# A hybrid attention layer on eight cores: the keys projected by token instead of by channel

**Profile.** How to read it: one execution, slowest core, us unless ns; L and a number is a source line. 1 busy time by engine, 2 the same in 40 slices (tenths; PEclk the granted TensorE clock), 3 DMA queues, 4 the chain that set the end, 5 groups by cost and what they waited for, 6 DMA issues and landing times.

```text
span 170.2 us, 2111 instructions; the slowest of 8 cores (168.8 to 170.3 us)
## 1 busy us (share of the span) xinstructions
PE 151.2 (89%) x709; PEld 121.2 (71%) x709; DVE 137.0 (80%) x215; ACT 102.8 (60%) x168; POOL 42.4 (25%) x40
## 2 busy tenths in 40 slices
PE   6499999999999968999999899979999999879800
PEld 5276788888878745888888688858787888557800
DVE  1276796499997999895899698599999999998651
ACT  4375890840994326757783476395559696548551
POOL 4000000208006928000008413635080000003460
PEclk9999999999999997899999999999999999999985
DMA  2899795247679051748749437553746984540002
GB/s 86 217 324 342 199 317 177 116 140 189 227 213 287 15 194 60 239 135 246 232 145 289 189 114 260 143 203 137 228 151 213 269 264 163 209 123 0 0 0 62
DMA packets 10889, 30.28 MB, mean 178 GB/s; under 512 B 1792, under 2 KB 3072, under 8 KB 10880
## 3 DMA queue, kind: packets, MB, share of 16 engines
q1 hardware_dynamic: 10880, 30.16, 56.3%
HBM read 29.89 MB, written 0.26 MB: 177 GB/s over the span
## 4 chain that ended last, share of the span: by engine, by line
PE 49%; DVE 24%; DMA 6%; POOL 5%; ACT 5%; issue 4%; SPq 4%; POOLq 0%; ACTq 0%; DVEq 0%
DVE ring L921 7%; DMA raw<-in_w_all 6%; PE ow L348 4%; PE ow L349 4%; PE vb L336 3%; PE vb L337 3%; PE vb L338 3%; PE ow L319 2%; SPq L244 2%; PE ow L321 2%; PE ow L320 2%; DVE usplit L921 2%; DVE arena L930 2%; DVE vsplit L974 2%; PE tr L402 1%
## 5 line engine op out<-in xcount | busy, mean ns | idle before, releaser
L921 DVE TENSOR_TENSOR ring<-raw,ring 128x1024 fp32r<-128x1024 f32 x44 | 62.3, 1437 | 3.3 <-ACT ring L637 3.1
L637 ACT ACTIVATE ring<-raw 128x1024 fp32r<-128x1024 f32 x44 | 45.1, 1051 | 5.0 <-DMA raw<-in_w_all 5.0
L1305 POOL TENSOR_TENSOR arena<-arena,rope_r 128x512 f32<-128x512 f32 x8 | 12.7, 1591 | 47.0 <-DVE arena L931 47.0
L1306 POOL TENSOR_TENSOR arena<-arena 128x512 f32<-128x512 f32 x8 | 16.5, 2061 | 0.6
L348 PE MATMUL ow<-ring,uown 128*128 128x512 f32 x40 | 15.9, 397 | 0.8 <-DVE uown L1026 0.8
L349 PE MATMUL ow<-ring,uown 128*128 128x512 f32 x40 | 15.6, 390 | 0.0
L299 PE MATMUL kb<-usplit,ring 128*128 128x512 f32 x48 | 13.3, 440 | 2.6 <-ACT usplit L790 2.6
L299 PEld LDWEIGHTS kb<-usplit,ring 128*128 128x128 f32 x48 | 10.0, 216 | 6.2 <-issue 4.0
L336 PE MATMUL vb<-ring,usplit 128*128 128x512 f32 x32 | 13.6, 424 | 0.1
L338 PE MATMUL vb<-ring,usplit 128*128 128x512 f32 x32 | 12.8, 399 | 0.0
L337 PE MATMUL vb<-ring,usplit 128*128 128x512 f32 x32 | 12.7, 398 | 0.0
(11 more groups left out here) (217 smaller groups left out, 388.6 us busy)
## 6 DMA issues: line engine op xcount, KB each, us to landing
raw<-in_w_all SPq DMA_DIRECT2D x48, 512.0 KB, 4.3
arena<-in_x_t SPq DMA_DIRECT2D x8, 256.0 KB, 7.3
raw<-in_w_all SPq DMA_DIRECT2D x2, 256.0 KB, 6.1
rope_r<-in_rope SPq DMA_DIRECT2D x1, 512.0 KB, 9.2
raw<-in_w_all SPq DMA_DIRECT2D x1, 384.0 KB, 9.4
mask<-in_mask_in SPq DMA_DIRECT2D x1, 256.0 KB, 5.2
rope_r<-in_x_own SPq DMA_DIRECT2D x1, 256.0 KB, 6.5
arena<-in_g_final SPq DMA_DIRECT2D x1, 256.0 KB, 4.9
```

The costliest lines, as they stand in the source:

```text
L637: A(split_slot(j)[0], raw[:, j % RAW, :], ACT.Copy).then_inc(w_hi, 1)
L921: V_.tensor_tensor(lo, raw[:, j % RAW, :], hi.bitcast(f32), ALU.subtract).then_inc(w_lo, 1)
L1305: link(G.tensor_tensor(shuf[:, u % 2, :], shuf[:, u % 2, :], rope_r[:, 1, :], ALU.mult))
L1306: G.tensor_tensor(rot[:, u % 2, :], rot[:, u % 2, :], shuf[:, u % 2, :], ALU.add).then_inc(roped, 1)
```

**Old kernel.**

| | before |
|---|---|
| runs, us | 173.83, 173.81, 172.65 (median 173.81) |
| profiled execution, slowest core's span, us | 170.3 (page: 170.2) |
| all cores' spans, us | 168.8 to 170.3 |
| TensorE busy / weight load busy | 151.2 (89%) / 121.2 (71%) |
| VectorE busy | 137.0 (80%) |
| ScalarE / GpSimd busy | 102.8 (60%) / 42.4 (25%) |
| DMA | 30.28 MB, mean 178 GB/s |

**Task.**

```
u = rmsnorm(h, g_mix[i]);  proj = einsum('bsd,de->bse', u, w_in[i])
mq, mk, mv, dq, dk, dv, z = split(proj)
m_out = moba_attention(mq, mk, mv)            # softmax(q k^T / 8) v, rope on q and k
d_out = rmsnorm((softmax_1 - lam * softmax_2) v, g_subln) * (1 - lambda_init)
y = concat([m_out, d_out]) * silu(z);         h = h + y @ w_out
h = h + sigmoid(rmsnorm(h, g_ple) @ w_ple_gate) * (p @ w_ple);   out = rmsnorm(h, g_final)
```

**Patch.**

- **Keys by token.** `keys(n, kt)`, n = 0 or 1, now works as `values` does, with tokens stationary and 512 key channels (four units) moving, through one helper `project`. `k_evict` (ScalarE) copies the four banks to SBUF with the token's 1/rms as scale. `keys_rotate` (VectorE) rotates only the 16 channels of each head that need it. `turn_keys(u)` (TensorE) transposes one unit with four 128x128 transposes into bank `ou`; `k_round` and `k_rest` read it there.
- **Queries** are rotated by token too (`queries_rotate`, 64 partitions), before `own_turn`; 1/rms and the factors 1/8 and 0.5 go into `own_copy` and `own_sum`. The q0 group stands inside the first key stage, z0 follows, then q1 and z1. `z_start`, `q_start`, the broadcast of 1/rms over partitions and the product with the rope tables go away. The rope tables are loaded as 32 rows and transposed once (`turn_table`).
- **GpSimd** keeps four tiny powers and the first memsets. The sums around them, and the gain of the result's lower half, go to VectorE.
- **Start.** x tile 0 in halves; the first weight tile alone, in halves, issued by ScalarE's queue, with g_mix in the first half's rows; nine warm-up products. Small constants come in one DMA of 386 columns (`misc`).
- **Orders** of all engines, tiles and loads are new. The last gate columns are finished in steps of 128, the stores are cut at column 384 and issued by two engines.

```diff
-        + [("k", 7, 0), ("v", 1, 2), ("v", 1, 3), ("out", 0, 0), ("out", 1, 0), ("ple", 0, 0), ("ple", 1, 0)]
...
+USES = tiles("k00 k01 q00 k02 q01 q02 q03 k03 z00 v00 z01 z02 v01 z03 q10 v02 v03 q11 k10 q12 k11 q13 k12 z10 k13 "
+             "z11 v10 z12 z13 v11 out00 v12 v13 out10 out01 out11 ple00 out02 out03 out12 out13 ple10 gate00 "
...
-WARM = 7
+WARM = 9
...
+    KBANK = [[ow, tr, sc, ou], [vb0, vb1, kb0, kb1]]
+    VBANK = [vb0, vb1, kb0, kb1]
...
+            def project(banks, j, kt, ready, done):
+                w_h, w_l = row_block(j, kt % 2)
+                for t in range(ST):
+                    u_h, u_l = (usplit[:, kt, i, t * P:(t + 1) * P] for i in range(2))
+                    mm(banks[t][:, :], u_h, w_h, start=kt == 0, stop=False)
+                    mm(banks[t][:, :], u_h, w_l, start=False, stop=False)
+                    last = mm(banks[t][:, :], u_l, w_h, start=False, stop=kt == KT - 1)
...
+            def turn_keys(u):
+                pe_eng.wait_ge(k_roped, u // CU + 1)
+                for t in range(ST):
+                    last = nc.tensor.transpose(ou[:, t * P:(t + 1) * P], ktok[:, t, c], ident)
...
+            def k_evict(n, t):
+                A(ktok[:, t, :], KBANK[n][t][:, :], ACT.Copy, scale=rms4[:, t:t + 1]).then_inc(k_out, 1)
...
-                V_.stream_shuffle(shuf[:, u % 2, :], KBANK[u][:, :], PAIRS)
-                V_.tensor_tensor(rot[:, u % 2, :], KBANK[u][:, :], rope_r[:, 0, :], ALU.mult).then_inc(k_read, 1)
+            def rotate(x, cos_part, sin_part, cos, sin, parts, count):
+                V_.tensor_tensor(cos_part, x, cos, ALU.mult)
+                V_.tensor_tensor(sin_part[low], x[high], sin[low], ALU.mult)
+                V_.tensor_tensor(sin_part[high], x[low], sin[high], ALU.mult).then_inc(parts, 1)
+                return V_.tensor_tensor(x, cos_part, sin_part, ALU.add)
+            def keys_rotate(n):
+                dve.wait_ge(k_out, ST * (n + 1))
...
-                V_.tensor_tensor(ksplit[:, u % 2, 1, :], rot[:, u % 2, :], ksplit[:, u % 2, 0, :].bitcast(f32), ALU.subtract).then_inc(k_lo, 1)
+                V_.tensor_tensor(ksplit[:, u % 2, 1, :], ou[:, :], ksplit[:, u % 2, 0, :].bitcast(f32), ALU.subtract).then_inc(k_lo, 1)
...
-                link(G.tensor_tensor(shuf[:, u % 2, :], shuf[:, u % 2, :], rope_r[:, 1, :], ALU.mult))
-                G.tensor_tensor(rot[:, u % 2, :], rot[:, u % 2, :], shuf[:, u % 2, :], ALU.add).then_inc(roped, 1)
...
+            act.dma_start(raw_all[:, 0:HEAD_COLS], w_all[NT, :, 0:HEAD_COLS]).then_inc(w0_in[0], 16)
+            act.dma_start(raw[:, 0, COLS:TILE], w_all[0, :, COLS:TILE]).then_inc(w0_in[1], 16)
```

More of the change, by code:

```diff
@@ new lines, in _ @@
+            turn_table()
+            own_chunk(0, 0)
+            keys(0, 5)
+            own_chunk(0, 1)
+            own_chunk(0, 2)
+            token_sums()
+            keys(0, 6)
+            own_chunk(0, 3)
+            keys(0, 7)
+            values(0, 0)
+            own_chunk(1, 0)
+            values(0, 1)
+            turn_keys(0)
+            own_chunk(1, 1)
+            own_turn(0)
+            own_chunk(1, 2)
+            turn_keys(1)
+            values(0, 2)
+            score(0)
@@ L542, in _ @@
+            values(0, 3)
+            own_chunk(1, 3)
             score(1)
+            values(0, 4)
+            turn_keys(2)
+            own_chunk(2, 0)
+            values(0, 5)
             turn_probs(0)
-            values(1, 1)
-            for c in range(0, 4):
-                own_chunk(1, c)
+            values(0, 6)
             score(2)
             turn_probs(1)
-            weigh_values(0)
-            values(1, 2)
-            keys(4, 0)
-            keys(4, 1)
-            score(3)
@@ new lines, in _ @@
+            own_chunk(2, 1)
+            turn_keys(3)
+            keys(1, 0)
+            keys(1, 1)
+            turn_probs(2)
+            weigh_values(0)
+            score(3)
+            own_chunk(2, 2)
+            weigh_values(1)
+            keys(1, 2)
+            keys(1, 3)
+            turn_probs(3)
+            weigh_values(2)
+            own_chunk(2, 3)
+            own_turn(1)
+            keys(1, 4)
+            weigh_values(3)
+            keys(1, 5)
+            own_chunk(3, 0)
@@ new lines, in _ @@
+            head_sums()
+            own_turn(2)
+            keys(1, 6)
+            head_rstd()
+            keys(1, 7)
+            own_chunk(3, 1)
+            values(1, 0)
+            values(1, 1)
+            turn_keys(4)
+            own_chunk(3, 2)
+            own_chunk(3, 3)
+            turn_keys(5)
+            score(4)
+            values(1, 2)
+            turn_keys(6)
+            own_turn(3)
+            values(1, 3)
+            score(5)
+            mix_out(0, 0)
+            values(1, 4)
@@ L909, in _ @@
             gate_tanh(2)
[L910 to L911 removed]
+            gate_tanh(3)
+            f_square(0)
+            f_square(1)
+            f_square(2)
+            f_square(3)
             scale_lower()
```

995 lines of the change are left out of this document (504 added, 491 removed).

**Estimate beforehand.** TensorE was taken as the bound from 21 to 57 us, elsewhere waiting, partly for a late VectorE. Terms -0.65 - 2.8 - 5.8 + 3.8 - 0.6 - 0.2 + 1.5 = -4.75 gave span 165.5, time 169.1 us, range 165.8 to 173.6.

**After the run.** Change in run time: -2.9%.

The changed kernel is faster: 0.971 of the time of before (95% interval 0.962 to 0.980); two later groups, of the same kernel file, gave 0.974 (0.969 to 0.979) and 0.979 (0.975 to 0.984). The profiled execution took 168.35 us with a span of 166.1, against a median of 173.81 and a span of 170.3; the forecast was 169.1 and 165.5. The plain medians of this comparison (187.69 after, 177.17 before) mean little, since in many executions of both kernels some of the cores had a granted clock near 0.82 in place of 0.98, and the ratio leaves those out.

A forecast was written before the change was run, and what follows sets the result against it.

The forecast's parts named there:

- Step 1: First real matmul: with g_mix's DMA gone it starts at 5.35 us against 6.00, -0.65 us.
- Step 2: Start-up: warm-ups join the stream and the clock rises sooner, 1.5 us lost instead of 4.3, -2.8 us.
- Step 3: Rotation: VectorE is relieved, TensorE's waits at 62 us, `score(4)` and z's first chunk go, -5.8 us.
- Step 4: Work added on TensorE: key transposes, small table transposes and a gate chunk in more instructions, +3.8 us.
- Step 5: Projections after attention: output wait 1.3 us for 0.8, the first gate's 1.1 covered by `embed(1)`, -0.6 us.
- Step 6: The end, from last matmul through scalings and stores: -0.2 us, bounds -1 and +1.
- Step 7: New small waits: 0.3 us at `weigh_values(4)` plus 1.2 for order slips, +1.5 us, bounds 0 and 6.
- A: Rival: order slips around the key evictions and half clock after them take the gain, 172.9 us, chance 0.13.
- B: Rival: the start starves because weight tiles load late before 35 us, +7 us, time 176, chance 0.11.
- C: Rival: TensorE's denser stream is held at 1.2 GHz for 10 us more, +4.7 us, time 173.8, chance 0.04.
- D: Rival: more gain than forecast, no slip and no start-up wait, 166.7 us; forecast together with it 0.72.

The follow-up runs named there:

- the run without the sine part: Kernel before with GpSimd's product and sum of the rotation left out, rounding waiting for VectorE's cosine part instead: ratio 0.963, mean span 164.14 us.
- the idle work: Changed kernel plus 18 elementwise GpSimd operations that nobody waits for: 0.989 of the time of before, mean span 167.33 us, +1.7 on changed.
- the table: Changed kernel with the rotation table loaded already laid out by token, without its transposes and copy: 0.977 of the time of before, mean span 165.51 us.

**Why the prediction was right, and where it was not.**

**Step 1 missed.** The first real matmul came at 7.01 on core 0, not 5.35 (cores 3 and 4 had it at 5.35), and in the mean 0.2 us earlier than before, not 0.65. The step took the still DMA at 4 to 5 us for g_mix's. That DMA is gone and the hole is not; the same stretch of core 0 after (length, TensorE's busy time and instructions, granted clock, DMA share, GB/s):

```profile
4.00:5.00 1.00, 1.00 (x4) 1.00 0.32 10
```

Also the step priced what does not count: the second weight tile set the 61st matmul, whenever the first one came.

**Step 2 missed**, and was the largest error: -2.8 forecast; steps 1 and 2 together gave -0.25 on the slowest core and -0.76 in the mean. The wait for the second weight tile was foreseen, with its low part done at 12.3 us; it was done at 13.2 to 15.2, and seven of the eight cores waited 0.5 to 1.2 us for it. The step added up ScalarE's list and had no term for the loads. Its own sum has the rounding of that tile begin at 9.4 us; the second x tile landed only at 7.1 to 8.8, and the weight tile at 10.9 to 12.65. Why so late stays open. The 3.4 us at half clock in before filled time that data would have taken. For the changed kernel the 13 warm-ups show it. For the one before its own trace does: core 4 started its stream at full clock from the first matmul, waited 0.83 and 0.50 us, and came to the 61st at 23.19, where the mean is 23.46.

**Step 3 held in size.** -5.8 was forecast, the run without the sine part gave -6.0, and the split is at 1217 ns. The mechanism holds too, GpSimd slowing VectorE and VectorE keeping TensorE waiting: that alone is 2.6 of the 6.0. One term was credited wrongly: the 0.6 at z's first chunk stays (0.64) when GpSimd's work is left out, so the rotation did not cause it. The slack of 0.7 at `turn_keys(0)` was about right: none waited there in the first profile, five cores of sixteen in the next two (0.31 to 0.65 us), and six of eight with the idle work (0.59 to 1.07). But the first `turn_keys` came at 43.49, not before 41, by the late start.

**Step 4 held**: 0.112 us per transpose on the whole (forecast 0.11), and 0.3 us in the mean for the table, whose transposes take 0.61 (forecast 0.5).

**Step 5 was too small**: the gate's wait is gone, and the wait before the output projection is 0.5 and not 1.3, so -1.4 in place of -0.6.

**Step 6**: -0.06 (-0.09 in the mean of the cores), not -0.2. VectorE's product of the first 512 columns stands in front of the sums of squares, which the step had not looked at; but moving it gained nothing either.

**Step 7**, an allowance of +1.5 for new waits, was not needed in the first profile; in the later two the waits at `turn_keys(0)` named above are of its kind. With the 0.8 of step 5 it makes 2.3 of the 2.9 us by which the middle was underrated; 0.6 stays unassigned.

**Rivals.** A (order slips) did not happen, although its mechanism, a wait of the turned keys, was near: it took 0.65 us at most in the changed kernel. B (a starved start) did not cost its 7 us, yet its sign came, TensorE waiting for weight parts before 35 us, and its cause, late loads, is what ate steps 1 and 2. C did not happen in the profiled execution: TensorE's granted clock was 0.982 over the span on core 0 (0.971 on the slowest core of before). D had no slips, as measured, but its start did not come.

**What to carry to other kernels.**

Before pricing a clock loss at the start, find the load that ends last there: half clock that fills a wait is free, and work moved in front of it is given back. Set each load's landing beside the first instruction that uses it: here the waits named VectorE, and behind VectorE and ScalarE stood a tile that had landed 0.02 to 0.23 us before. Moving elementwise work off GpSimd is worth the chain it breaks and, here nearly as much again, what it does to VectorE; with TensorE the bound, each transposition added costs its full 0.11 us, so the exchange pays only while the first exceeds the second. With eight cores loading at once, judge edits of 0.3 us by the mean span of the cores, since the slowest moves by over 1 us with the loads.

**What the runs showed of the hardware.**

- When operations of VectorE and GpSimd contend, the second is hurt, however small: GpSimd's power of 64 elements went from 0.66 to 0.93 us behind VectorE's product, VectorE's step of 256 columns from 0.41 to 1.17 behind GpSimd's.
- VectorE's steps with one operand in PSUM were not touched by GpSimd (0.60 for two, beside a product of 1.26).
- The first 264 KB, issued at 0.74 us, were there between 4.07 and 5.89 us by core, changing cores between executions, and holding back the core's other loads did not narrow it (4.08 to 6.69). The second weight tile, 512 KB issued at 3.06 behind them, took 7.8 to 9.6 us to land.
- Neither the pause in front of the stream nor the pace of the last warm-ups tells by itself at which clock the stream starts. In the first profile cores 1, 2 and 6 had their last warm-ups 0.23 us apart and, after pauses of 0.73 to 1.55 us, a stream at 0.31 to 0.34 for three starts and then 0.23; cores 0, 5 and 7 had them 0.43 apart, and after 1.3 to 1.5 us 7 to 14 matmuls at 0.43. But in the second profile core 0, with 0.23 and a pause of 1.89, fell to 0.43 after two starts; in the third, core 0 with 0.43 and a pause of 0.80, and in the trace of before core 4 with 0.43 and a pause of 1.75, went on at 0.31 to 0.34 and then 0.23. What decides stays open.
